# Block 1 of a three-block network: the first two column chunks of the output product run beside the attention

### What does this kernel compute?

```python
def first_block(x, c, ctx, c_ctx, norm_g, w_ada, b_ada, w_in, conv_sc, rpb, ...):
    mod = jax.nn.silu(c) @ w_ada[l] + b_ada[l]
    shift, scale, gate = jnp.split(mod, 3, axis=-1)
    ...
    hl = rmsnorm(x, norm_g[l]) * (1.0 + scale[:, None, :]) + shift[:, None, :]
    hc = rmsnorm(ctx, norm_g[l]) * (1.0 + scale_c) + shift_c
    zl = jnp.split(hl @ w_in[l], PROJ_SPLITS, axis=-1)
    zc = jnp.split(hc @ w_in[l], PROJ_SPLITS, axis=-1)
    kc, vc = heads(zc[5]), heads(zc[6])
    ya = short_conv_branch(zl[0], zl[1], zl[2], zl[3], conv_sc[l])
    yb = neighbourhood_attention(heads(zl[4]), heads(zl[5]), heads(zl[6]), kc, vc, rpb[l])
    yb = yb * jax.nn.silu(zl[7])
    yc = conformer_branch(zl[8], zl[9], zl[10], conv_cf[l], conv_cf_b[l], ln_cf_g[l], ln_cf_b[l])
    y = jnp.concatenate([ya, yb, yc], axis=-1) @ w_out[l]
    x = x + gate[:, None, :] * y
    return rmsnorm(x, final_g)
```

### What was edited?

- **Output product.** 14 of the 32 units (chunks 0 and 1 on row tiles 0 to 6) become steps behind the branches' own in the stage with the attention; BESIDE goes from 0.83 to 1.05, and six empty steps (LAST) come between the last head and the last turned output. The other 18 units follow in `out1`, in the order OUT_LAST.
- **Operands.** Row tiles are split one by one once their attention output is there, and the weight chunks 0, 1 and 2 are loaded within the stage; chunk 3 is loaded behind the last head. The rest parts of chunks 0, 1, 3 and of the row tiles are made by GpSimd instead of VectorE.
- **Opening.** The context's rows are modulated and split in a step X of their own at the end of the opening; the four gate products share one bank and one addition.
- **Block 2.** ScalarE's splits of block 2's first weights come ahead of the copy of the second half of the keys.

```diff
...
             modulate(p, s)
             project1(p, s)
             mix1(p, s)
-        p.leave_slots()
-        with ExitStack() as c2:
-            return out1(p, s, c2)
+            return out1(p, s)
 def modulate(p, s):
...
 ADA = (0, 4, 1, 5, 2, 6, 3, 7)
 START = [s.split(".") for s in ("W.0 N.0 N.1 W.1 R.0 N.2 N.3 W.2 M.0 N.4 N.5 W.3 R.1 N.6 N.7 W.4 M.1 N.8 N.9 C.0 W.5 R.2 "
-                                "C.1 C.2 W.6 M.2 C.3 A.0 W.7 R.3 A.1 S.0 G.0 M.3 A.2 A.3 G.1 G.2 G.3").split()]
+                                "C.1 C.2 W.6 M.2 C.3 A.0 W.7 R.3 A.1 S.0 G.0 M.3 A.2 A.3 G.1 G.2 G.3 X.0").split()]
 def pe_modulate(p, s, T):
...
                [(cs2[:, k, :], w.w[:, k, :]) for k in range(KT)]).then_inc(*T.fill(u, n % 2 == 1))
             w.done = u.full
         if step == "G":
-            u = s.U["gate", n] = p.g.next()
-            T.wait_ge(*u.before)
+            if n == 0:
+                s.U["gate"] = p.s.next()
+                T.wait_ge(*s.U["gate"].before)
+            u = s.U["gate"]
             T.wait_ge(*s.t_gw[n])
-            mm(T, u.x[0:2, 0:256], [(cs2[:, k, :], s.gw[n][:, k, :]) for k in range(KT)]).then_inc(*T.fill(u))
+            mm(T, u.x[0:2, n * 256:n * 256 + 256], [(cs2[:, k, :], s.gw[n][:, k, :]) for k in range(KT)]
+               ).then_inc(*T.fill(u, n == 3))
         if step == "M":
             u = s.U["mod", c] = p.g.next()
             T.wait_ge(*u.before)
...
             gv = vec(p, "norm_g")[:, 2 * c:2 * c + 2].unsqueeze(2).broadcast_to([128, 2, 2])
             v.scalar_tensor_tensor(split(s.ab[:, c, :], 2), split(m[:, 4:8], 2), 1.0, gv, ALU.add, ALU.mult
                                    ).then_inc(*V.step())
-        if step == "G":
-            u, cols = s.U["gate", n], slice(n * 256, n * 256 + 256)
+        if step == "G" and n == 3:
+            u = s.U["gate"]
             V.wait_ge(*u.full)
             V.wait_ge(*s.t_brow)
-            v.tensor_tensor(s.grow[:, cols], u.x[0:1, 0:256], s.brow[:, cols], ALU.add).then_inc(*V.free(u))
-            s.K["grow", n] = V.prev
+            v.tensor_tensor(s.grow, u.x[0:1, :], s.brow, ALU.add).then_inc(*V.free(u))
+            s.K["grow"] = V.prev
         if step == "A":
             V.own()
-            for N in (s.N, s.Nc):
-                for h in range(2):
-                    V.wait_ge(*N.U[N.n - 1, h].free)
+            for h in range(2):
+                V.wait_ge(*s.N.U[NT - 1, h].free)
             for q in range(2):
-                k = 2 * c + q
-                for w, x in ((0, p.hT), (1, s.hcT)):
-                    v.tensor_scalar(x[:, k, :], x[:, k, :], s.ab[:, c, 2 * q + w:2 * q + w + 1],
-                                    m_of(s, c, q, w), ALU.mult, ALU.add).then_inc(*V.give(s.s_mod))
+                modulate_rows(s, V, p.hT, 2 * c + q, 0)
             low_parts(p, s, V, 2 * c)
-def m_of(s, c, q, w):
-    return s.modT[:, c, 2 * q + w:2 * q + w + 1]
+        if step == "X":
+            for h in range(2):
+                V.wait_ge(*s.Nc.U[1, h].free)
+            for k in range(KT):
+                modulate_rows(s, V, s.hcT, k, 1)
+def modulate_rows(s, V, x, k, w):
+    c, q = k // 2, 2 * (k % 2) + w
+    V.e.tensor_scalar(x[:, k, :], x[:, k, :], s.ab[:, c, q:q + 1], s.modT[:, c, q:q + 1], ALU.mult, ALU.add
+                      ).then_inc(*V.give(s.s_mod))
 def low_parts(p, s, L, k):
-    L.wait_ge(*s.s_high.at(2 * k + 2))
-    for (hi, lo), x in ((both_parts(p), p.hT), (s.hcp, s.hcT)):
-        L.e.tensor_tensor(lo[:, k, :], x[:, k, :], hi[:, k, :].bitcast(F32), ALU.subtract).then_inc(*L.step())
+    hi, lo = both_parts(p)
+    L.wait_ge(*s.s_high.at(k + 1))
+    L.e.tensor_tensor(lo[:, k, :], p.hT[:, k, :], hi[:, k, :].bitcast(F32), ALU.subtract).then_inc(*L.step())
     s.ready[k].append(L.prev)
...
             s.Nc.round(n, act_norm, p, A)
         if step == "A":
             for k in (2 * c, 2 * c + 1):
-                A.wait_ge(*s.s_mod.at(2 * k + 2))
-                for (hi, _), x in ((both_parts(p), p.hT), (s.hcp, s.hcT)):
-                    a.activation(hi[:, k, :], x[:, k, :], ACT.Copy).then_inc(*A.give(s.s_high))
+                A.wait_ge(*s.s_mod.at(k + 1))
+                a.activation(both_parts(p)[0][:, k, :], p.hT[:, k, :], ACT.Copy).then_inc(*A.give(s.s_high))
+        if step == "X":
+            for k in range(KT):
+                A.wait_ge(*s.s_mod.at(KT + k + 1))
+                a.activation(s.hcp[0][:, k, :], s.hcT[:, k, :], ACT.Copy).then_inc(*A.give(s.s_high))
         if step == "S":
             act_splits(p, A)
...
             low_parts(p, s, G, 2 * int(n) + 1)
         if step == "S":
             pool_splits(p, G)
+        if step == "X":
+            for k in range(KT):
+                G.wait_ge(*s.s_high.at(KT + k + 1))
+                G.e.tensor_tensor(s.hcp[1][:, k, :], s.hcT[:, k, :], s.hcp[0][:, k, :].bitcast(F32), ALU.subtract
+                                  ).then_inc(*G.step())
+            s.context_ready = G.prev
 def sp_modulate(p, s, SP):
...
         src = p.a["w_ada"][0, :, 2 * D + n * 256:2 * D + n * 256 + 256].rearrange("(k p) c -> p k c", p=128)
         SP.e.dma_start(s.gw[n], src).then_inc(s.t_gw[n][0], 16)
     p.sp_chunks()
-    SP.wait_ge(*s.K["grow", 3])
+    SP.wait_ge(*s.K["grow"])
     SP.e.dma_start(p.gr, s.grow).then_inc(s.t_grow[0], 16)
...
     def context_keys(ch, c, w):
         u = s.U["kc", ch, c] = p.g.next()
         T.wait_ge(*u.before)
+        T.wait_ge(*s.context_ready)
         for k in range(KT):
             ins = three(T, u.x[:, 0:256], (w.block(p.high, k, 0), w.block(p.low, k, 0)), [x[:, k, :] for x in s.hcp],
                         k == 0, k == KT - 1)
...
 def mix1(p, s):
     s.s_osb, s.s_conv = p.sig("attention_out"), p.sig("short_conv_done")
     first, second = p.lanes[0], p.lanes[1]
-    run(both(pe_attention1(p, s, first["T"]), pe_branches1(p, s, second["T"]), BESIDE))
-    run(both(dve_attention1(p, s, first["V"]), dve_branches1(p, s, second["V"]), BESIDE))
-    run(both(act_attention1(p, s, first["A"]), act_branches1(p, s, second["A"]), BESIDE))
+    run(both(pe_attention1(p, s, first["T"]), chain(pe_branches1(p, s, second["T"]), pe_out_beside(p, s, second["T"])), BESIDE))
+    run(both(dve_attention1(p, s, first["V"]), chain(dve_branches1(p, s, second["V"]), dve_out_beside(p, s, second["V"])), BESIDE))
+    run(both(act_attention1(p, s, first["A"]), chain(act_branches1(p, s, second["A"]), act_out_beside(p, s, second["A"])), BESIDE))
     pool_branches1(p, second["G"])
-    run(both(sp_attention1(p, s, p.sp), sp_branches1(p), BESIDE))
-BESIDE = 0.83
+    pool_out_beside(p, s, second["G"])
+    run(both(sp_attention1(p, s, p.sp), chain(sp_branches1(p, s), sp_out_beside(p, s, p.sp)), BESIDE))
+BESIDE = 1.05
+LAST = 6
 def pe_scores1(p, s, T, n):
...
         if h == 0 and j:
             out_turned(j - 1)
         yield
+    yield from rest(LAST)
     out_turned(7)
...
             V.wait_ge(*u.full)
             v.tensor_copy(s.qT[:, :, j * 128 - 128:j * 128], split(u.x[:, :], 128)).then_inc(*V.free(u))
         yield
+    yield from rest(LAST)
 def act_scores1(p, s, A, n):
...
         if h == 0 and j and j % 2 == 0:
             out_turned(j - 1)
         yield
+    yield from rest(LAST)
+    A.wait_ge(*s.s_osb.at(8))
+    act_out_weight(s.o, A, 2)
     out_turned(7)
...
         if n + 2 < 64:
             yield
         yield
-def sp_branches1(p):
+    yield from rest(LAST)
+def sp_branches1(p, s):
     for chunk in range(10):
         yield from rest(2 * KT - 1)
         p.sp_chunks(p.nloaded + 1)
+        if chunk in (7, 8):
+            p.sp_weights(p.wloaded + 1)
         yield
...
             yield from pe_split_T(p, s, T, f"{name}{c}", win[:, c0 + c * 128:c0 + c * 128 + 128], 128, ())
     for name, c0 in (("b", 256), ("sg", 768), ("cg", 3584)):
         yield from pe_split_T(p, s, T, name, win[:, c0:c0 + 256], 256, ())
...
+    gate = gate1(s, A, ACT.Silu, lambda c, h: [s.K["cg", 0, h] if c else s.K["sg", 1, h]])
+    def last(c, h, u):
+        if (c, h) == (1, 0):
+            act_out_weight(s.o, A, 0)
+        if (c, h) == (1, 1):
+            A.wait_ge(*s.K["cg", 1, 0])
+            act_out_tile(s.o, A, 0)
+            act_out_tile(s.o, A, 1)
+        gate(c, h, u)
+    yield from on_split_T(p, s, "cg", 256, A, last, act_splits)
+OUT_BESIDE = [(ch, t) for ch in range(2) for t in range(6)] + [(0, 6), (1, 6)]
+OUT_LAST = [(2, 0), (2, 1), (2, 2), (2, 3), (3, 0), (2, 4), (3, 1), (2, 5), (3, 2), (2, 6), (3, 3), (0, 7), (3, 4), (1, 7),
+            (3, 5), (2, 7), (3, 6), (3, 7)]
 class AddOut:
...
+    def __init__(self, p, s):
...
+def pe_out_unit(p, o, T, ch, t):
+    u = o.U[ch, t] = p.g.next()
+    T.wait_ge(*u.before)
+    T.wait_ge(*o.s_w[ch].at(1))
+    T.wait_ge(*o.s_tile.at(3 * t + 3))
+    h, l = o.highs[ch], o.lows[ch]
+    for k, pair in enumerate(o.pairs[t]):
+        ins = three(T, u.x[:, 0:256], pair, (h[:, k, :], l[:, k, :]), k == 0, k == KT - 1)
```

(228 more changed lines are left out.)

### Where does the old version spend its time?

How to read it: one execution, slowest core, us unless ns; L and a number is a source line. 1 busy time by engine, 2 the same in 40 slices (tenths; PEclk the granted TensorE clock), 3 DMA queues, 4 the chain that set the end, 5 groups by cost and what they waited for, 6 DMA issues and landing times. The chain is left out here.

```text
span 3798.9 us, 50325 instructions
## 1 busy us (share of the span) xinstructions
PE 3538.0 (93%) x21152; PEld 2955.1 (78%) x21152; DVE 1675.2 (44%) x3029; ACT 1104.4 (29%) x2028; POOL 800.9 (21%) x784
## 2 busy tenths in 40 slices
PE   7999888799889989899999999999899998899999
PEld 3898666687767556677999999989877786696789
DVE  4543544462578678515333333335543434113431
ACT  3113223431433332234222212224333322231330
POOL 3221000022211121116211111113411122222451
PEclk9999999999889999999999999999999999899999
DMA  6112211311001112125211111112111111111342
GB/s 220 45 34 62 60 55 53 128 56 51 23 23 26 41 48 57 55 84 191 83 45 45 51 50 45 45 34 79 34 55 55 40 45 37 43 51 51 101 155 101
DMA packets 253574, 242.83 MB, mean 64 GB/s; under 512 B 12946, under 2 KB 202530, under 8 KB 253348
## 3 DMA queue, kind: packets, MB, share of 16 engines
q1 hardware_dynamic: 239524, 214.44, 19.0%
q10 hardware_dynamic: 13824, 25.17, 1.7%
HBM read 201.82 MB, written 37.75 MB: 63 GB/s over the span
## 5 line engine op out<-in xcount | busy, mean ns | idle before, releaser
L357 PE MATMUL pg<-t,t 128*128 128x256 f32 (+2 forms) x9912 | 1882.6, 344 | 64.5 <-POOL t L490 16.2
L357 PEld LDWEIGHTS pg<-t,t 128*128 128x128 f32 (+1 forms) x9912 | 1499.0, 192 | 320.0 <-issue 91.9
L490 POOL TENSOR_TENSOR t<-t,t 128x512 fp32r<-128x512 f32 x330 | 430.2, 1330 | 1602.1 <-ACT t L479 1602.1
L357 PE MATMUL pg<-t 128*128 128x256 f32 (+5 forms) x4162 | 695.6, 325 | 8.7 <-ACT t L2692 3.6
L357 PEld LDWEIGHTS pg<-t 128*128 128x128 f32 (+3 forms) x4162 | 588.8, 190 | 91.1 <-issue 18.9
L357 PEld LDWEIGHTS po<-t 128*128 128x128 f32 (+2 forms) x2694 | 363.6, 192 | 52.6 <-issue 23.0
L357 PE MATMUL po<-t 128*128 128x64 f32 (+5 forms) x2694 | 393.5, 296 | 11.4 <-ACT t L1597 4.3
L369 PE MATMUL pg<-t 128*128 128x128 f32 x1160 | 182.5, 287 | 152.2 <-DVE t L2483 27.4
L357 PE MATMUL po<-t,t 128*128 128x512 f32 (+2 forms) x1512 | 296.0, 346 | 3.6 <-DVE t L822 2.5
L369 PEld LDWEIGHTS pg<-t 128*128 128x128 f32 x1160 | 136.6, 146 | 205.9 <-issue 59.5
L357 PEld LDWEIGHTS po<-t,t 128*128 128x128 f32 (+1 forms) x1512 | 233.7, 188 | 44.4 <-issue 6.1
(11 more groups left out here) (386 smaller groups left out, 2627.1 us busy)
## 6 DMA issues: line engine op xcount, KB each, us to landing
t<-in_w_in_dram SPq DMA_DIRECT2D x130, 512.0 KB, 4.3
t<-in_w_ff_dram SPq DMA_DIRECT2D x32, 1024.0 KB, 5.4
gates_between<-t ACTq DMA_DIRECT2D x96, 256.0 KB, 2.3
t<-gates_between SPq DMA_DIRECT2D x96, 256.0 KB, 2.9
t<-in_w_ada_dram SPq DMA_DIRECT2D x12, 1024.0 KB, 11.2
t<-in_tb_dram SPq DMA_DIRECT2D x32, 288.0 KB, 2.7
t<-in_x_dram SPq DMA_DIRECT2D x16, 512.0 KB, 10.2
t<-in_tb_dram SPq DMA_DIRECT2D x32, 256.0 KB, 2.7
```

The lines of the kernel that those rows point to most:

```text
L357: ins = T.e.matmul(out, a, b, start=start and i == 0, stop=stop and i == n - 1, skip_group_check=True)
L490: G.e.tensor_tensor(p.low[:, i, x], p.raw[:, i, x], p.high[:, i, x].bitcast(F32), ALU.subtract).then_inc(*(G.give(p.s_wlow) if part == m - ...
```

### How fast was the old version?

| what | value |
|---|---|
| time, median of 3 runs | 3803.01 us (3797.53 to 3818.07) |
| time of the profiled execution | 3800.15 us |
| span in the trace | 3798.9 us, mean granted clock 0.969 |
| TensorE busy | 3538.0 us (93%) |
| VectorE busy | 1675.2 us (44%) |
| ScalarE busy | 1104.4 us (29%) |
| GpSimd busy | 800.9 us (21%) |

### Faster or slower?

Change in run time: -0.64%.

The changed kernel takes 3781.1 us (median of 9 runs, 3771.9 to 3787.8) against 3804.3 us (9 runs): a ratio of 0.9936, 95% interval 0.9925 to 0.9948, so 23 to 24 us faster. The forecast was 3766 us, range 3744 to 3788.

The account below looks back on a forecast made before the run. The prediction took TensorE to bound block 1. Its terms, 20 + 12 + 5 + 4 - 4 = 37 us less, gave 3766 us, range 3744 to 3788.

Parts of the forecast that it names:

- its first wait: Start of out1: TensorE's 12.6 us wait for first weights, their split and first tiles goes almost wholly, 12 us saved.
- a late weight chunk: Output product: chunk 3's weights load only behind the last head, and five units may not cover their split, 4 us lost.
- an opening without the context: End of the opening: its 9.7 us wait shortens by 5 us once VectorE no longer handles the context there.
- 4 us on the earlier split: Start of block 2: the 6.8 us wait for GpSimd's split of its weights loses 4 us by ScalarE's earlier split.
- One reading behind the term: Opening: the 9.7 us wait was said to come from VectorE modulating and splitting both x and the context.
- half of the moved work hidden, 20 us: Attention stage: of 39 us in 14 moved units, half fits into some 42 us of TensorE waits, 20 us saved.

### Why was the prediction right in direction and 15 us too far?

**The main cause of the measured gain** is that TensorE waits less in block 1, for the same products. From the attention's first scores to the last unit of the output product its idle time fell from 59.9 to 47.1 us; the waits at the end of the opening fell by 7.7 us and the one before block 2 by 6.1 us. Two groups of edits make it up. The context taken off the opening's path and the earlier split of block 2's weights, put alone into the kernel before, gave 3792.8 us against 3802.1 (ratio 0.9973), about 10 of the 24 us. The rest, about 14 us by the ratios (0.9936 over 0.9973, an estimate that is good to some 6 us by the two intervals), is the output product beside the attention. It works only as a pair: the denser ratio (BESIDE, the steps of other work for each step of the attention) raised from 0.83 to 1.05 alone made the kernel 26 us slower (3828.3 us). The changed kernel with the ratio put back to 0.83, which leaves 13 of the 14 moved units behind the attention, took 3803.5 us, and with the ratio kept and all 14 units behind it 3804.8 us, both the time of the kernel before.

**The start of the output product: right in the main.** I expected 12 us from its first wait and a loss of 4 us on a late weight chunk. The waits went from 13.7 to 4.3 us, 9.4 us where the two terms gave 8. The late chunk I named, the fourth, cost nothing; the wait that stayed, 3.3 us, is for VectorE's subtraction for the third chunk, which it makes only after its addition for the last of the 14 moved units.

**Opening and split order: somewhat better than forecast in the trace.** I had put 5 us on an opening without the context and 4 us on the earlier split. The last waits of the opening fell from 10.6 to 2.9 us and the attention starts 8.5 us earlier; the 6.8 us wait before block 2's first product is gone. Undoing them one at a time cost 5.5 and 3.3 us by the medians, so about 9 together, as forecast. One reading behind the term was incomplete: the old 9.7 us wait was ended by VectorE's addition that frees the bank of a gate product, queued behind the modulations of x and the context. The new opening both takes the context away and spares that bank; the two were not undone one by one.

**The step that failed: "half of the moved work hidden, 20 us".** By the idle time it measured 2.8 us. I treated the 42 us of TensorE's waits in the attention stage as one pool that any filler can use. Idle time there fell only from 45.3 to 42.5 us. The pool had parts (heads are the 64 steps of the attention, counted from 0):

- In heads 0 to 32 idle time was 25.9 us, 15.0 us of it waits for the exponentials, and the denser branches did fill them: idle time fell by 10.0 us, and 69 more matmuls cost 2.7 us.
- In heads 33 to 63 hardly any such wait was left (0.3 us). There TensorE waited for banks that filler itself occupies: 12.9 us for gates in ScalarE's queue. More filler didn't fill these: they were 14.1 us in the kernel before with the denser ratio alone, and 17.0 us in the changed kernel, where splits of weights and row tiles stand ahead of two gates in the same queue; that these splits are the reason was not tested. And the moved units added 6.1 us of waits for their own additions on VectorE; idle time in these heads rose from 19.4 to 26.6 us.
- The last 11 heads, where the moved units stand, had only 5.5 us of idle time before, since branches stood there. The units took the place of a filler that had moved forward; they did not find empty waits.

**The clock, which the sum did not have.** From the first scores to the last unit, TensorE was at half clock (a granted clock of 0.5) for 41.0 us before and 47.8 us after, and its products kept it busy for 442.8 instead of 439.1 us, so 3.7 us were lost. The traces' sum is then 8.5 + 6.0 + 9.4 + 2.8 - 3.7 = 23.0 us, against 23.5 us between the two starts of block 2. This sum gives the opening and the split order 14.5 us and the output product 8.5, where the timed kernels give about 10 and 14. The traces are of one execution each, and executions of one kernel lie some us apart by the clock alone; which share is nearer stays open.

**What the moved units are worth where they stand** depends on what they are compared with. Against bare last heads it is much: the last 11 heads took 58.4 us with 179 more matmuls and 54.0 us bare, though the 179 take 21 us elsewhere in the output product. Of the 16.5 us hidden 6.1 us are idle time and the rest the clock (0.97 against 0.74). The kernel with the same ratio and the units behind the attention took 24 us more than the changed one. Against the kernel before, where other work stood there, it is the 14 us above.

**Two theories of mine fell.** The first was that the interleaving hid nothing, since idle time had hardly changed. It predicted 3781 us for the changed kernel with the ratio put back to 0.83, and 3803.5 was measured: behind the attention the units met 13.6 us of new waits, for the splits of the row tiles and for VectorE, in the place of the old 13.7. The second was that the missing gain had gone into gates made dearer by the denser ratio: with the Silu of the gates left out, idle time fell by 7.4 us in the changed kernel and by 6.2 us in the one before, and the times by 14 and 11 us by the medians, 8 and 11 us by the ratios. The gates cost nearly as much before; a difference of up to some 5 us, which these two traces show with the clock counted in, is not ruled out. ScalarE's table load before such a gate took 1.28 us. The Trainium skill (ScalarE: Activation LUTs, What ACT_TABLE_LOAD costs) gives about 1283 ns for the load and a further drain of about 1380 ns for each switch; the trace agrees with the first and shows no room for the second, as the load began 0.02 us after the instruction before it (555.98 + 0.19 to 556.19) and the gate 0.02 us after the load's end (557.49).

**What stays open:** why the changed kernel with the ratio put back to 0.83, its units behind the attention, gains nothing at all. It has the two small parts, worth 10 us alone, and its idle time in the stage is that of the kernel before. Its profiled execution had 24 us more half clock there, but the mean clock of its timed runs, 0.9676, is only slightly below that of the kernel before, 0.9684. By an estimate from these numbers (0.7 us of idle time, 3 us of clock) some 6 us of the 10 are not placed, with an interval of about 5 us either way on its time. The waits for the row tiles' splits were not taken away by themselves.

### What carries over to other kernels?

Before idle time is counted as room for other work, list it by releaser and by stretch: here the waits for something that the filler does not use (the exponentials) took filler, while those for banks and queues that the filler shares did not shrink and in part grew. Where a filler is made denser, something must stand where it then ends, since the bare dependent chain here paid twice, in waits and in the clock. And a moved piece is to be compared with what stood in its new place before.

### What did the runs show of the hardware that was not expected?

The granted clock falls in stretches without any long wait. In the last 11 heads with nothing beside them TensorE was busy for 41.6 of 54.0 us (the ratio kept, the units behind the attention) and for 45.8 of 57.5 us (the denser ratio alone). The mean granted clock was 0.74 and 0.68; it went back and forth between its two levels, 1.2 and 2.4 GHz. The longest single wait of the second kernel in these heads was 1.7 us. With products beside the same heads (52.1 busy of 58.4 us) the clock was 0.97. TensorE's waits in the second kernel from 646 to 749 us (total, times, longest), a stretch that begins ahead of the last 11 heads (688.5 to 746.0 us) and takes in the last gates (L1335) and the wait behind the last head (L1561):

```profile
PE pg L369 <- ACT t L1577: 7.0, 6, 1.3
PE po L357 <- ACT t L1597: 5.5, 6, 1.1
PE pg L357 <- ACT t L1335: 1.8, 1, 1.8
PE po L357 <- DVE t L1541: 1.7, 1, 1.7
PE pg L369 <- DVE t L1561: 1.6, 1, 1.6
PE pg L369 <- ACT t L1335: 0.3, 1, 0.3
```

The Trainium skill (TensorE: Matmul & The Clock Gate, What's actually happening) says that the throttled state is the default and that activity releases it. The traces agree as far as they go: the clock was lower where TensorE had less to do. No wait of over 1.7 us stood in the 11 heads with the clock of 0.68. Whether it is the short waits or the kind of products in these heads that loses the clock, no run here separates.

Executions of one kernel differ in where the clock falls: the changed kernel's nine runs had mean clocks of 0.967 to 0.970 and times of 3772 to 3788 us. The profiled one took 3771.9 us, 9 us less than the median, so a single profile of this kernel is not to be trusted for a difference of a few us in the whole time.
